# Order of small work around TensorE in a four-layer transformer block chain: joint chunk products, fillers, splits and attention order

## The diff under test

It moves work in eight places. `together` waits for the low part of a chunk before any of its products, instead of making the products with the high part first. The post-norms fill with two float32 products instead of five f16 ones. The second gate of pw1 is computed behind the group sums of the first norm instead of in two pieces around their reduction. In the convolution stage ScalarE's `shift` of chunk j - 1 moves behind the sigmoid of chunk j from j = 2 on, and VectorE's split of half 2 moves behind the gate product of j = 1. In MLA attention TensorE's scores of head 2 move behind the wait for the last query chunk, and ScalarE does the exponentials of a step first and the quarter splits last. In the even stage the splits of halves 10 to 14 and the rounds of the top-k search (`take`) change places with the pairs' work.

```diff
--- before.py
+++ after.py
@@ -202,7 +202,7 @@
 
 CONV_SPLITS = ((2,), (3,), (4,), (5,), (6, 7), (8,), (9, 10), (11,))
 
-LOW_SPLITS = ((), (3,), *CONV_SPLITS[2:])
+LOW_SPLITS = ((), (2, 3), *CONV_SPLITS[2:])
 
 BANDED = TAP_SET * TAP_STEPS * BAND
 
@@ -631,23 +631,12 @@
                     if c == kc - 1:
                         last.then_inc(product[name], 1)
 
-            def together(name, n, xh, xl, norm, squares=True):
+            def together(name, n, xh, xl, fresh):
 
                 arrived(2 * FIRST[name] + (n - 1) // 2)
                 for c in range(DC):
-                    if squares and c:
-                        add_square(norm, c - 1)
-                    pe.wait_ge(x_hi_ready, SPLIT_AT[norm] + c + 1)
-                    for j in range(n):
-                        wh, wl = weights(FIRST[name] % 2, (j * DC + c) * P, P)
-                        pe.matmul(ps[:, j, 0:T], wh, xh[:, c, :], start=(c == 0), stop=False)
-                        pe.matmul(ps[:, j, 0:T], wl, xh[:, c, :], start=False, stop=False)
-                    pe.wait_ge(x_lo_ready, SPLIT_AT[norm] + c + 1)
-                    for j in range(n):
-                        wh, wl = weights(FIRST[name] % 2, (j * DC + c) * P, P)
-                        last = pe.matmul(ps[:, j, 0:T], wh, xl[:, c, :], start=False, stop=(c == DC - 1))
-                        if c == DC - 1:
-                            last.then_inc(product[name], 1)
+                    fresh(c)
+                    part(name, FIRST[name] % 2, 0, n, DC, xh, xl, c)
 
             def rows(out, s, o, n, kc, xh, xl, t, fresh=None):
 
@@ -705,7 +694,7 @@
                         last = pe.matmul(ps[:, 6 + t, 0:1], sq[:, DC - 1, P * t:P * t + P], k("ones", 1), start=False,
                                          stop=True)
                     last.then_inc(summed, 1)
-                    fill(5, 4)
+                    keep_warm(2)
                     pe.wait_ge(inverted, i + 1)
                     for t in range(TT):
                         last = pe.matmul(ps[:, 5, P * t:P * t + P], by_token[:, 2 + t:3 + t].to_broadcast([P, P]), k("ident"),
@@ -726,6 +715,14 @@
                 last = pe.matmul(STAT, k("ones"), sq[:, c, :], start=(c == 0), stop=(c == DC - 1))
                 if c == DC - 1:
                     last.then_inc(summed, 1)
+
+            def begun(name):
+
+                def fresh(c):
+                    if c:
+                        add_square(name, c - 1)
+                    pe.wait_ge(x_lo_ready, SPLIT_AT[name] + c + 1)
+                return fresh
 
             def hidden(ready, n):
 
@@ -909,26 +906,14 @@
 
             def gate_or_value(n):
 
-                if n == 0:
-                    pe.wait_ge(early_lo, 1)
+                if n < 2:
+                    pe.wait_ge((early_lo, lo_split)[n], 1)
                 elif n % 2 == 0:
                     arrived(2 * u0 + n // 2)
                 if n >= 3:
                     pe.wait_ge(drained["pw1"], n - 2)
                 features(ps[:, n % 3, 0:T], (u0 + n // 4) % 2, n % 4 * DC * P, DC, x_hi, x_lo,
                          None if n else normed("mix_pre_0")).then_inc(product["pw1"], 1)
-
-            def second_gate(first, end):
-
-                if first == 0:
-                    pe.wait_ge(lo_split, 1)
-                for c in range(first, end):
-                    wh, wl = weights(u0 % 2, (DC + c) * P, P)
-                    pe.matmul(ps[:, 1, 0:T], wh, x_hi[:, c, :], start=(c == 0), stop=False)
-                    pe.matmul(ps[:, 1, 0:T], wh, x_lo[:, c, :], start=False, stop=False)
-                    last = pe.matmul(ps[:, 1, 0:T], wl, x_hi[:, c, :], start=False, stop=(c == DC - 1))
-                if end == DC:
-                    last.then_inc(product["pw1"], 1)
 
             def sum_groups():
 
@@ -939,10 +924,8 @@
                     last = pe.matmul(ps[BAND * g:BAND * g + BAND, 3, 0:T], k("ones", BAND), sq[:, c, :], start=(c < TAP_SET),
                                      stop=(c >= TAP_SET))
                 last.then_inc(group_summed, 1)
-                second_gate(0, 2)
                 pe.wait_ge(group_taken, 1)
                 pe.matmul(STAT, k("shares"), tmp[:, 0, :], start=True, stop=True).then_inc(summed, 1)
-                second_gate(2, DC)
 
             def copy_rows(j):
 
@@ -985,6 +968,7 @@
 
             gate_or_value(0)
             sum_groups()
+            gate_or_value(1)
             for j in range(1, DC):
                 gate_or_value(2 * j)
                 copy_rows(j - 1)
@@ -1022,7 +1006,7 @@
             pe.wait_ge(ln_step, 3)
             rows_of(8, 7).then_inc(ln_rows, 1)
             fill(24, 4)
-            together("pw2", 3, x_hi, x_lo, "layer_norm", False)
+            together("pw2", 3, x_hi, x_lo, normed("layer_norm"))
             linear("pw2", 4, x_hi, x_lo, done=3)
             sums("mix_post_0")
             keep_warm(4)
@@ -1040,7 +1024,7 @@
                     wait_from(pe, drained[one], i * 8 + (n + 1 - RING))
                     features(ps[:, n % RING, 0:T], (u0 + s) % 2, j * DC * P, DC, x_hi, x_lo).then_inc(product[one], 1)
 
-                together(one, 3, x_hi, x_lo, f"ffn_pre_{layer}")
+                together(one, 3, x_hi, x_lo, begun(f"ffn_pre_{layer}"))
                 add_square(f"ffn_pre_{layer}", DC - 1)
                 for n in range(3, 8):
                     hidden_chunk(0, n)
@@ -1064,7 +1048,7 @@
 
 
             pe.wait_ge(late_loaded, 48)
-            together("kv", 2, f_hi, f_lo, "mix_pre_1")
+            together("kv", 2, f_hi, f_lo, begun("mix_pre_1"))
             add_square("mix_pre_1", DC - 1)
             linear("kv", 3, f_hi, f_lo, done=2)
             u = FIRST["dq"]
@@ -1124,9 +1108,8 @@
                     pe.wait_ge(turned, 5)
                     pe.wait_ge(drained["uq"], 6)
                     attention(0, 2)
-            attention(2, 3)
             pe.wait_ge(drained["uq"], 12)
-            attention(3, behind="wo")
+            attention(2, behind="wo")
             linear("wo", 4, x_hi, x_lo, done=2)
             sums("mix_post_1")
             keep_warm(4)
@@ -1218,7 +1201,7 @@
                 last.then_inc(dots, 1)
 
 
-            together("even", 3, x_hi, x_lo, "attn_0")
+            together("even", 3, x_hi, x_lo, begun("attn_0"))
             add_square("attn_0", DC - 1)
             chunk(3, 0, 3 * D)
             swap_index(0)
@@ -1592,19 +1575,6 @@
 
                 H = HEADS
                 for i in range(MLA_STEPS):
-                    hd = i - OUT_LAG - 1
-                    if 0 <= hd < H:
-                        act.wait_ge(A["out"], hd + 1)
-                        act.activation(x_hi[:, hd, :], mla_out(hd), ACT.Copy, scale=SX).then_inc(A["o_hi"], 1)
-                    for g, q in spread(i, False):
-                        quarter(g, q)
-                    hd = i - TURN_LAG
-                    if 0 <= hd < H:
-                        act.wait_ge(A["turn"], hd + 1)
-                        if hd >= 2:
-
-                            act.wait_ge(A["out"], hd - 1)
-                        act.activation(probsT[:, hd % 2, :], ps[:, (6, 2)[hd % 2], 0:SPAN], ACT.Copy).then_inc(A["probsT"], 1)
                     if i < H:
                         act.wait_ge(A["peak"], i + 1)
                         if i >= 3:
@@ -1616,6 +1586,19 @@
                             last = act.activation(probs[:, i % 3, sl], scores[:, b, sl], ACT.Exp, bias=peak[:, b, 2 + t:3 + t],
                                                   accum_out=peak[:, b, 4 + t:5 + t])
                         last.then_inc(A["exp"], 1)
+                    hd = i - TURN_LAG
+                    if 0 <= hd < H:
+                        act.wait_ge(A["turn"], hd + 1)
+                        if hd >= 2:
+
+                            act.wait_ge(A["out"], hd - 1)
+                        act.activation(probsT[:, hd % 2, :], ps[:, (6, 2)[hd % 2], 0:SPAN], ACT.Copy).then_inc(A["probsT"], 1)
+                    hd = i - OUT_LAG - 1
+                    if 0 <= hd < H:
+                        act.wait_ge(A["out"], hd + 1)
+                        act.activation(x_hi[:, hd, :], mla_out(hd), ACT.Copy, scale=SX).then_inc(A["o_hi"], 1)
+                    for g, q in spread(i, False):
+                        quarter(g, q)
 
             def exp_pair(kind, p):
 
@@ -1698,11 +1681,13 @@
                 act.activation(sq[:, j, :], conv[:, j, :], ACT.Square).then_inc(conv_drained, 1)
 
             for j in range(DC):
-                if j:
-                    shift(j - 1)
+                if j == 1:
+                    shift(0)
                 act.wait_ge(drained["pw1"], 2 * j + 1)
                 act.activation(m[:, 2 * (j % 2), :], m[:, 2 * (j % 2), :], ACT.Sigmoid, bias=v("b_pw1", DC + j)).then_inc(
                     sigmoids, 1)
+                if j > 1:
+                    shift(j - 1)
                 band(j)
                 for g in CONV_SPLITS[j]:
                     if g >= 4:
```

(21 more changed lines are left out.)

## The program it belongs to

```python
def first_block(x, ...):
    for layer in range(DEPTH):                       # DEPTH = 2
        if layer == N_A_LAYERS:                      # N_A_LAYERS = 1
            k_nope, k_rope, v = mla_shared_kv(h, ...)
        hn = rms_norm(h, mix_pre_g[layer])
        if layer < N_A_LAYERS:
            m = conformer_conv(hn, ...)              # pw1, GLU, 31-tap conv, layer_norm, silu, pw2
        else:
            m = mla_attention(hn, ...)               # 8 heads, 128 + 64 wide queries
        h = h + rms_norm(m, mix_post_g[layer])
        f = squared_relu_mlp(rms_norm(h, ffn_pre_g[layer]), w_ff1[layer], w_ff2[layer])
        h = h + rms_norm(f, ffn_post_g[layer])
    return h

def second_block(x, ...):
    for layer in range(DEPTH):
        h = rmsnorm(x, attn_norm[layer])
        if layer % 2 == 0:
            proj = h @ w_in_even[i]                  # the "even" stage
            fox_out = fox_attention(fq, fk, fv, log_f)
            o_lat = dsa_attention(q_lat, q_rope, c_kv, k_rope, iq, ik, iw, dsa_topk)   # top 64 keys
            dsa_out = jnp.einsum('bshr,rhv->bshv', o_lat, w_uv[i])
            x = x + jnp.concatenate([fox_out, dsa_out], axis=-1) @ w_out_even[i]
        else:
            x = x + moba_attention(mq, mk, mv) @ w_out_odd[i]
        x = x + conv_glu_ffn(rmsnorm(x, ffn_norm[layer]), ...)
    return rmsnorm(x, final_norm)
```

## Where the time went without the edit

| | |
|---|---|
| time, median of 3 runs (lowest to highest) | 1167.17 us (1164.99 to 1168.28) |
| the profiled execution: time, span | 1168.28 us, 1166.4 us |
| mean granted TensorE clock | 0.995 of full speed |
| busy: TensorE, VectorE, ScalarE, GpSimd | 1143.9, 828.7, 657.9, 131.6 us |
| chain of waits, by engine | TensorE 89%, VectorE 7%, ScalarE 2%, issue 1% |
| TensorE busy from 345 to 374 us (MLA attention) | 28.78 of 29.00 us |
| TensorE busy from 600 to 660 us (even stage) | 57.11 of 60.00 us |

### One profiled run, no edit

How to read it: one execution, slowest core, us unless ns; L and a number is a source line. 1 busy time by engine, 2 the same in 40 slices (tenths; PEclk the granted TensorE clock), 3 DMA queues, 4 the chain that set the end, 5 groups by cost and what they waited for, 6 DMA issues and landing times.

```text
span 1166.4 us, 26682 instructions
## 1 busy us (share of the span) xinstructions
PE 1143.9 (98%) x10651; PEld 974.7 (84%) x10651; DVE 828.7 (71%) x1320; ACT 657.9 (56%) x1019; POOL 131.6 (11%) x168
## 2 busy tenths in 40 slices
PE   9999999999999999999999999999999999999998
PEld 7778888888778888888877688888887778888887
DVE  6786777655786886655569759777666666987664
ACT  7664675433667476433475657564456656765432
POOL 0000200000203200000243220000124531000010
PEclk9999999999999999999999999999999999999999
DMA  8661375555362465555453337654575343755451
GB/s 338 259 206 53 103 245 208 178 187 211 113 249 96 136 240 190 206 182 185 152 203 109 110 109 254 211 175 149 181 256 181 110 165 107 262 192 190 149 178 56
DMA packets 31468, 206.59 MB, mean 177 GB/s; under 512 B 3488, under 2 KB 3872, under 8 KB 10144
## 3 DMA queue, kind: packets, MB, share of 16 engines
q1 hardware_dynamic: 31104, 205.00, 51.3%
q10 hardware_dynamic: 288, 0.52, 0.1%
HBM read 204.46 MB, written 1.05 MB: 176 GB/s over the span
## 4 chain that ended last, share of the span: by engine, by line
PE 89%; DVE 7%; ACT 2%; issue 1%; POOL 0%; DVEq 0%
PE ps L617 20%; PE ps L618 20%; PE ps L619 20%; PE ps L970 2%; DVE w_lo L2233 2%; PE ps L741 1%; PE ps L1397 1%; PE ps L880 1%; PE ps L648 1%; PE ps L1399 1%; PE ps L1398 1%; PE ps L726 1%; PE ps L882 1%; PE ps L881 1%; PE ps L643 1%
## 5 line engine op out<-in xcount | busy, mean ns | idle before, releaser
L1480 ACT ACTIVATE w_hi<-staged 128x2048 f16<-128x2048 f32 (+2 forms) x195 | 344.8, 1784 | 237.8 <-PE ps L619 229.2
L617 PE MATMUL ps<-f_hi,w_hi 128*128 128x256 f16 x1596 | 435.0, 273 | 0.2 <-issue 0.2
L618 PE MATMUL ps<-f_lo,w_hi 128*128 128x256 f16 x1596 | 435.0, 273 | 0.0
L619 PE MATMUL ps<-f_hi,w_lo 128*128 128x256 f16 x1596 | 435.0, 273 | 0.0
L2233 DVE SCALAR_TENSOR_TENSOR w_lo<-staged,w_hi 128x2048 f16<-128x2048 f32 (+2 forms) x195 | 415.0, 2142 | 24.2 <-ACT w_hi L1480 24.0
L617 PE MATMUL ps<-x_hi,w_hi 128*128 128x256 f16 x696 | 189.8, 273 | 0.6 <-DVE tmp L2586 0.6
L618 PE MATMUL ps<-x_lo,w_hi 128*128 128x256 f16 x696 | 189.7, 273 | 0.0
L619 PE MATMUL ps<-x_hi,w_lo 128*128 128x256 f16 x696 | 189.7, 273 | 0.0
L618 PEld LDWEIGHTS ps<-f_lo,w_hi 128*128 128x128 f16 x1596 | 156.2, 98 | 19.3
L617 PEld LDWEIGHTS ps<-f_hi,w_hi 128*128 128x128 f16 x1596 | 156.2, 98 | 18.6 <-issue 0.4
L619 PEld LDWEIGHTS ps<-f_hi,w_lo 128*128 128x128 f16 x1596 | 156.2, 98 | 18.0
(11 more groups left out here) (375 smaller groups left out, 1790.9 us busy)
## 6 DMA issues: line engine op xcount, KB each, us to landing
staged<-weights SPq DMA_DIRECT2D x165, 1024.0 KB, 5.2
staged<-weights SPq DMA_DIRECT2D x32, 704.0 KB, 4.3
xn<-bands SPq DMA_DIRECT2D x3, 512.0 KB, 9.9
m<-bands SPq DMA_DIRECT2D x3, 512.0 KB, 8.0
cst<-constants SPq DMA_DIRECT2D x1, 1027.0 KB, 7.9
h<-x_turned SPq DMA_DIRECT2D x2, 512.0 KB, 4.6
staged<-weights SPq DMA_DIRECT2D x2, 512.0 KB, 6.9
qT<-bands SPq DMA_DIRECT2D x2, 512.0 KB, 11.5
```

Of the source, the lines that this page charges most:

```text
L617: pe.matmul(out, wh, xh[:, c, :], start=(c == 0), stop=False)
L618: pe.matmul(out, wh, xl[:, c, :], start=False, stop=False)
L619: last = pe.matmul(out, wl, xh[:, c, :], start=False, stop=(c == kc - 1))
L1480: act.activation(w_hi[:, s, o:o + n], staged[:, s, o:o + n], ACT.Copy, scale=SW).then_inc(hi_split, 1)
```

## A guess before measuring

The prediction took TensorE to bound the kernel (1143.9 of 1166.4 us busy). Its terms, 3.2 + 0.8 + 0.55 + 1.0 = 5.5 us, a little absorbed by later waits, gave 1172.2 us, range 1168.8 to 1176.0.

## Measured

Change in run time: +1.1%.

The changed kernel took 1175.70 us (median of 4 runs, 1175.21 to 1179.34) against 1166.08 us (median of 4, 1164.36 to 1168.28): a ratio of 1.0106, 95% interval 1.0089 to 1.0122. It is slower by about 12 us.

The account below looks back on a forecast made before the run.

Parts of the forecast that it names:

- four terms: Losses forecast: joint products 3.2 us, post-norm fillers 0.8, second gate of pw1 0.55, MLA attention 1.0.
- ScalarE's order in MLA attention: MLA attention: third head's scores no longer cover the last eviction, transposed probabilities queue behind a later head's exponentials; 1.0 us.
- scores that no longer cover an eviction: MLA attention: the third head's scores no longer cover the last eviction; 0.6 us.
- Late start of the joint products: `together`: no product before the low part; 0.7 us for each of four calls, 0.4 us for kv, together 3.2 us.
- Fillers of the post-norms: Four post-norms: two float32 fillers end later than five half-width ones; 0.2 us each, 0.8 in all.
- Second gate of pw1: pw1's first norm: without the gate's first products between group sums and the next product, TensorE idles about 0.55 us.
- Even stage: Even stage: delaying a weight split mostly eats TensorE's existing wait of 2.0 us at L1196; counted as 0.

## Looking back

### Why the prediction was too low

The main cause of the loss is the new order of ScalarE's work in two stages. In MLA attention it cost 4.2 us (26.6 us before, 30.8 after). In the convolution, putting the old order back took the kernel from 1.0106 to 1.0054 of the time before, some 6 us, in part through TensorE's clock. The prediction gave the first 1.0 us and the second nothing.

The direction was right. The median of 1175.70 us lies within the range of 1168.8 to 1176.0, but by luck: three of its four runs are of the faster six executions, and 21 of 27 took 1177.8 us or more. The forecast was 5.0 us more than before (its four terms add up to 5.55), and the comparison of the runs gives 1.06%, some 12 us. In the two profiled executions the spans differ by 7.9 us: 4.2 in MLA attention and 3.7 in small terms that the prediction had listed. The rest lies in the convolution and in TensorE's clock behind it, where the two traces happen to come out even (71.3 and 71.4 us from the first row copies to the fillers; the one of before had a granted clock of 0.67 from 88 to 92 us). Step by step:

- **Under-sized: ScalarE's order in MLA attention.** The change does the exponentials of a step first and the high part of an older output behind them. The prediction gave 1.0 us to this stage, 0.6 of them to scores that no longer cover an eviction. The stage lost 4.2 us (26.6 us before, 30.8 after), and all of it to the order: with ScalarE's order alone put back it took 26.6 us again, and the kernel's ratio to before fell from 1.0106 to 1.0059; with that order alone changed in the kernel before it took 30.5 us, a ratio of 1.0033. The moved scores cost nothing. What the prediction missed is a loop between ScalarE and VectorE: exponentials, transposed probabilities, the high part of an older output, its low part on VectorE, a quarter of a weight split there, the peaks of the next head, and then the next exponentials. It took 3.48 us a step, and TensorE's output, which needs the low part, followed it. With the high part alone moved to the front of the step, 2.9 of the 4.2 us came back; the other 1.4 belong to the transposed probabilities and the quarter splits, and were not parted. The 1.0 us had no chain behind it: the prediction spoke of the transposed probabilities and not of the high part, although ScalarE was busy for 22.0 of 29.0 us there and TensorE for 28.8.
- **Left out: ScalarE's order in the convolution.** The diff puts ScalarE's shift (its copy of the rows that TensorE has laid out for the next products) behind the next sigmoid, and the prediction did not price it. The sigmoid waits for a product of VectorE that can lie behind a weight split of 2.29 us; ScalarE then idles 3.42 us, the last 1.3 of them with the row copies ready, and TensorE waits 1.13 us twice. With the shift put ahead of the sigmoid again, and VectorE's split of half 2 with it (0.6 us of wait), the ratio fell from 1.0106 to 1.0054. Part of this is TensorE's clock: in four of five traces with the changed order it was granted about half its full speed for some us behind the convolution (0.50 to 0.53), which cost 3.25 us in one of them. That the sigmoid holds the shift back is shown by the trace; why the clock falls with this order is not settled. The Trainium skill, in "TensorE: Matmul & The Clock Gate", section "Architectural detail: the array is 16× 32×32, not 1× 128×128", says that ScalarE and VectorE take their queues strictly in order. The trace agrees: the shift, whose rows were ready at 60.03 us, came behind the sigmoid, which began at 61.30.
- **Late start of the joint products: the mechanism held.** The change makes TensorE wait for the low part of a chunk before any product with it. For a projection behind a post-norm 0.75 us were forecast in the detail; TensorE now waits 0.95 us for the first low part, and from the `keep_warm` ahead to the last square's product behind, the projection took 0.74 us more (13.17 before, 13.91 after). In the projection behind the layer norm it was 0.3 us (0.7 forecast), and in the kv projection the end did not move (0.4 forecast): there VectorE's low parts set the pace. With joint products and fillers put back the ratio fell to 1.0076, about 3.5 us, with intervals that touch; 4.0 were forecast for both.
- **Fillers of the post-norms: right.** Two float32 fillers in place of five f16 ones made a post-norm 0.15 us longer, 0.2 forecast.
- **Second gate of pw1: right.** Moving it out of the first norm's reduction cost 0.65 us between the group sums and the first row copies, 0.55 forecast; with the two pieces put back the 0.65 us returned.
- **Even stage: near.** Nothing was forecast, as a later split would eat a wait of 2.0 us that was there. The later split made TensorE wait 2.1 us, the wait of 2.0 us behind it shrank to 0.7, and 0.9 us of waits for GpSimd went; the stage as a whole moved by less than 0.1 us in the two profiled executions. Both had a low clock in it; in two traces where it ran at full clock, the stage took, between the same two points, 44.6 us with the old order (only the attention changed) and 45.0 us with the new one (only the attention put back).

The sum that the prediction made was of the small, visible gaps on TensorE. These came to 3.7 us against 4.55 forecast. The two reorderings of ScalarE, which was busy for only 56% of the span, made most of the rest.

### What to carry to other kernels

An engine that is off the critical path by its busy share can still close the loop: when the order in its step is changed, follow the values of a step through every engine, in the order in which each engine takes its work, until the next step can start. The loop may close without the engine that bounds the kernel, as it did here between ScalarE and VectorE. Put first in a step what is ready (work for older heads), and last what waits for the newest; an operation whose input may stand behind a long copy elsewhere should not have ready work queued behind it. Where filler keeps TensorE's clock up through a chain of small steps, look at the granted clock of that stretch in several traces: here it made 3.25 us of difference between executions with the same work there.

### What the runs showed of the hardware

TensorE's granted clock in the fillers behind the convolution was not the same in all traces: 1.00 in the changed kernel's profile, 0.53 from 96 to 102 us with ScalarE's attention order put back, 0.50 from 96 to 98 us with the second gate put back. The last two lie near the lower of its two levels, 1.2 and 2.4 GHz. What came before: the convolution's products, then a wait of 1.4 to 1.6 us within the next small products. The wait alone does not decide it, as the changed kernel's profile has it too (1.4 us) at a clock of 1.00. In the kernel before, where the wait of 2.0 us stands ahead of the band sums, the clock was 0.67 from 88 to 92 us and 1.00 in the fillers.

That wait of 1.4 us lies between two of eight like records of small products, with no semaphore between them in the program; the profile shows no releaser. With the wait of 0.7 us ahead of the band sums it adds up to 2.0 us, as much as the one wait that the kernel before has ahead of its band sums, so it was moved rather than added. It moved with the order of ScalarE's and VectorE's work (with that put back, 1.9 us stood ahead of the band sums again) and not with TensorE's own order. What TensorE waits for there stays open.
